# Coefficients of the expert rows made pick by pick, and VectorE's share added one pick behind the dot

**Profiler page.** One profiled execution on the slowest core, in us unless ns is written; L12 is line 12 of the kernel. 1 busy time (PEld: TensorE's weight loads), 2 busy tenths in 40 slices (PEclk: granted clock), 3 DMA queues, 4 the chain that ended last, 5 costly groups with the idle time before them and its releaser, 6 DMA issues.

```text
span 1669.4 us, 13152 instructions
## 1 busy us (share of the span) xinstructions
PE 1305.7 (78%) x3884; PEld 651.4 (39%) x3884; DVE 1151.1 (69%) x2442; ACT 504.0 (30%) x1449; POOL 612.5 (37%) x523
## 2 busy tenths in 40 slices
PE   8998987888975887788886589779798546677654
PEld 4554733434732433333562244344374212222221
DVE  2217699755688767765679866775569888866666
ACT  2313233422233324422223313442323223332222
POOL 0002234432344333333334533333335444455551
PEclk9999998998998888899898799989899888888897
DMA  7987899999999999999999999999999999999995
GB/s 275 404 335 298 348 407 419 420 421 421 412 421 422 421 422 422 421 421 422 393 421 421 422 421 420 422 379 416 422 419 415 422 421 422 420 423 422 422 422 234
DMA packets 95313, 672.39 MB, mean 403 GB/s; under 512 B 12398, under 2 KB 12426, under 8 KB 14090
## 3 DMA queue, kind: packets, MB, share of 16 engines
q0 software_dynamic: 73728, 536.90, 77.9%
q1 hardware_dynamic: 21472, 134.63, 20.0%
q10 hardware_dynamic: 42, 0.03, 0.0%
HBM read 670.48 MB, written 1.05 MB: 402 GB/s over the span
## 4 chain that ended last, share of the span: by engine, by line
DMA 42%; PE 27%; DVE 19%; issue 6%; ACT 4%; POOL 2%; SPq 0%; DVEq 0%; POOLq 0%; ACTq 0%
DMA uv_ring<-in_peer_uv,ids 42%; PE ps L593 11%; PE ps L413 10%; DVE uv_ring L1293 7%; DVE h L1305 4%; PE ps L549 3%; PE ps L508 2%; POOL uv_ring L389 2%; ACT diag L885 1%; ACT coef L875 1%; PE ps L419 1%; ACT probs L803 1%; DVE pair_i L1190 1%; DVE pair_i L1193 1%; PE ps L499 1%
## 5 line engine op out<-in xcount | busy, mean ns | idle before, releaser
L593 PE MATMUL ps<-uv_ring,diag 128*128 128x512 f32 x1488 | 788.9, 678 | 314.3 <-ACT diag L885 297.5
L389 POOL DMA_INDIRECT uv_ring<-in_peer_uv,ids x512 | 611.1, 1193 | 1028.4 <-PE ps L593 610.3
L1293 DVE SCALAR_TENSOR_TENSOR uv_ring<-xf,uv_ring 128x1024 f32<-128x1024 f32 x512 | 623.0, 1224 | 334.0 <-DMA uv_ring<-in_peer_uv,ids 327.7
L593 PEld LDWEIGHTS ps<-uv_ring,diag 128*128 128x128 f32 x1488 | 305.0, 215 | 747.3 <-ACT diag L885 371.3
L871 ACT ACTIVATE acts<-dots 128x2 f32<-128x2 f32 x256 | 52.1, 203 | 932.6 <-DVE uv_ring L1293 932.4
L413 PE MATMUL ps<-w_ring,xT 128*128 128x512 f32 (+1 forms) x576 | 245.4, 581 | 4.3 <-ACT xT L828 4.3
L1305 DVE SCALAR_TENSOR_TENSOR h<-uv_ring,coef,h 128x1024 f32<-128x1024 f32 x140 | 179.6, 1283 | 34.5 <-ACT coef L875 34.2
L413 PEld LDWEIGHTS ps<-w_ring,xT 128*128 128x128 f32 x576 | 111.6, 196 | 133.2 <-issue 124.7
L885 ACT ACTIVATE diag<-ident,coef 128x128 f32<-128x128 f32 x372 | 135.8, 396 | 9.7 <-PE ps L593 1.7
L875 ACT ACTIVATE coef<-acts,gates 128x1 f32<-128x1 f32 x512 | 122.9, 287 | 8.4
L549 PEld LDWEIGHTS ps<-xT,w_ring 128*128 128x128 f32 x1024 | 116.7, 192 | 7.2 <-issue 5.9
(11 more groups left out here) (142 smaller groups left out, 702.5 us busy)
## 6 DMA issues: line engine op xcount, KB each, us to landing
w_ring<-in_w_halves SPq DMA_DIRECT2D x112, 1024.0 KB, 9.2
uv_ring<-in_w_halves SPq DMA_DIRECT2D x8, 1024.0 KB, 9.2
uv_ring<-in_peer_uv,ids POOLq DMA_INDIRECT x512, 14.9
w_ring<-in_w_halves SPq DMA_DIRECT2D x8, 512.0 KB, 9.4
keysT<-in_keys_t SPq DMA_DIRECT2D x2, 1024.0 KB, 11.0
h<-in_x SPq DMA_DIRECT2D x2, 512.0 KB, 7.1
out_trunk<-xf SPq DMA_DIRECT2D x2, 512.0 KB, 5.2
w_spT<-in_w_spatial_t SPq DMA_DIRECT2D x2, 128.0 KB, 11.7
```

The costliest lines, as they stand in the source:

```text
L389: pool.indirect_dma_start(out=uv_ring[:, n % RING, :, :].rearrange("p t d -> p (t d)"), out_offset=None, in_=peer_uv, in_offset=bass.Indir ...
L593: mm = pe.matmul(acc[:, j * BANK:(j + 1) * BANK], diag[:, i % DIAGS, :], uv_ring[:, n % RING, 1, j * BANK:(j + 1) * BANK], start=(c == 1), ...
L1293: vec.scalar_tensor_tensor(out=row, in0=xf[n // PICKS % BLOCKS][:, :], scalar=1.0, in1=row, op0=ALU.mult, op1=ALU.mult, accum_out=dots[:, ...
```

**Old kernel.**

- time, median of 3 runs: 1671.67 us (1670.52 to 1672.11)
- profiled execution: 1671.23 us, span 1669.4 us
- TensorE busy: 1305.7 us (78%)
- VectorE busy: 1151.1 us (69%)
- ScalarE busy: 504.0 us (30%)
- GpSimd busy: 612.5 us (37%)
- moved by DMA: 672.39 MB, mean 403 GB/s
- gathers (software queue): 536.90 MB, 77.9% of the engines' time
- longest share of the chain that ended last: DMA 42%, PE 27%, VectorE 19%

**Computes.**

```python
def block(args):                       # xt: tokens, et: experts (128 for each token), gt: gates
    xt, et, gt = args
    u = jnp.take(u_tab, et, axis=0)
    h = jax.nn.gelu(jnp.einsum('td,tkd->tk', xt, u), approximate=False)
    v = jnp.take(v_tab, et, axis=0)
    return jnp.einsum('tk,tkd->td', gt * h, v)
...
for l in range(DEPTH):
    ...
    h = h + merged @ w_out[l]
    h = h + peer(rms_norm(h, norm_ffn_g[l]), ...)
return rms_norm(h, final_norm_g)
```

**Change tried.** Two constants change. With `GROUP` 1, the loop of `gelus` has one Gelu, one product and at most one scaled tile for each pick, behind a wait for that pick's dot alone, and one step of `coef_ready` for each pick; the waits of VectorE's `v_pick` count picks in place of pairs. With `BEHIND` 1, VectorE issues the addition of pick n after the dot of pick n + 1, in place of n + 2. `take_acc`, which adds PSUM into `h` ahead of the last dot of a step, then waits for VectorE's additions up to one pick later. The ring, the order of the gathers and TensorE's program (5 picks behind) stay.

```diff
-GROUP = 2
+GROUP = 1
 SHARE = 4
 GROUPS = PICKS // GROUP
 TOTAL = STEPS * PICKS
 RING = 9
 LAG = 5
-BEHIND = 2
+BEHIND = 1
 DIAGS = 4
 RECENT = 16
 ROW = 256
```

**Forecast.** The prediction took the DMA engines to bound the kernel where the change acts. From 1671.7 us it took 1.3 us at the end and 0.9 us in short dips, giving 1669.5 us, range 1664 to 1674.5.

**Outcome.** The edit hardly moved the run time (-0.32%).

| | before | after |
|---|---|---|
| time, median of 9 runs | 1671.67 us (1669.05 to 1673.35) | 1666.04 us (1664.80 to 1667.19) |
| profiled execution | 1671.23 us, span 1669.4 us | 1665.75 us, span 1664.0 us |
| ScalarE busy | 504.0 us | 594.0 us |
| VectorE busy | 1151.1 us | 1151.3 us |
| gather, issue to landing, median | 14.9 us | 17.1 us |

The change makes the kernel 5.6 us faster: ratio 0.9968, 95% interval 0.9960 to 0.9977.

What follows compares the result with a forecast made beforehand.

Steps and rivals of the forecast that it cites:

- the likeliest case: Whole kernel: time stays within 0.2% of the kernel before, chance 0.57.
- the slow start: From 100 to 200 us, 312 GB/s, some 26 us lost: hangs on routing and weights, which stay, so no gain.
- earlier releases of slots: Ring slots once gathers run at 421 GB/s: one more gather queued and a longer wait there, no faster queue.
- short dips of the rate: Dips after the start, as 375 GB/s at 1110 to 1120 us, worth some 11 us: about 1 us filled, 0.9 summed.
- The cost on ScalarE: 256 more Gelu instructions at 203 ns, 52 us more on ScalarE, off the path as it waits 932 us for dots.
- The end: Behind the last dot: two additions left of three (4.07 us), pick 125's moving ahead; saves about 1.3 us.
- The feared loss: Between picks: ScalarE held by softmax and evictions, five late coefficients each costing 1.23 us, giving 1678 us; slower by over 0.2%: 0.15.

**Why the prediction was right in its direction and short in its size.**

**Forecast.** 1669.5 us, 2.2 us less than before, with no change beyond 0.2% as the likeliest case (0.57) and faster by more at 0.28. Measured were 1666.04 us, 5.6 us less, or 0.32% by the ratio. The time lay inside the range of 1664 to 1674.5 us, but the case forecast as likeliest did not come. That it lay inside is owed to the width of the range: the largest term of the gain stood in no sum.

**The main cause is one wait near the start, and the forecast ruled that stretch out.** It said that the slow start (312 GB/s from 100 to 200 us) hangs on routing and weights, which stay, and put it at nothing. In fact a coefficient was part of it. A pick is one expert of every token: a gather, a dot on VectorE, a coefficient on ScalarE, an addition on TensorE or VectorE. TensorE's program had the matmuls of pick 2 ahead of a query projection. In a pair, pick 2 waited for the dot of pick 3, which VectorE made only behind a layer norm, at 164.4 us; so the projection started at 170.3 us. Made singly, pick 2 let it start at 167.2 us, and what hangs on it (the eviction of the projection at 174.6 in place of 177.7 us, the addition of pick 4 at 177.5 in place of 180.8 us) came 3.1 to 3.3 us sooner, and with them GpSimd's next gather, issued at 178.4 in place of 181.5 us behind a slot that TensorE gives free. With picks 2 and 3 alone made singly the kernel took 1667.37 us beside 1671.36 us, 4.0 us less; with every pick single and VectorE one behind, except that picks 2 and 3 were a pair, it took 1669.53 us. So this one wait is worth 3.5 to 4 us of the 5.6 (4.0 by the first of these kernels; 3.5 by the second, as 1669.53 - 1666.04), with some 1.5 us of noise to each side. The gain outlives the start because the gathers are bound by the DMA rate afterwards: what the queue has moved by 200 us (1.3 MB more, or 3.1 us at 421 GB/s) it need not move later, and the last dot of the run started 4.1 us sooner, at 1653.2 in place of 1657.3 us.

The Trainium skill states in "TensorE: Matmul & The Clock Gate", section "The mechanism", that matmuls start and end in the order of the program, without reordering. The trace agrees: in the kernel after the projection began at 167.2 us, and in the kernel before only at 170.34 us, as the matmuls of pick 2 (166.82 us, 3.69 us long, with ends that are modelled) drained.

**The forecast that earlier releases of slots do not help while the queue is full fits the runs.** With the whole change gathers lay in the queue 17.1 in place of 14.9 us, and the rate stayed at 421 GB/s. All picks singly with VectorE two behind took 1667.16 us, 0.2 us less than picks 2 and 3 alone (1.0 us less by the ratios, 0.9973 and 0.9979, whose intervals overlap). The forecast also put 0.9 us (about 1 us in its words) on short dips of the rate that slots released sooner would fill. Whether they came cannot be told from noise: the changed kernel without the single picks 2 and 3 gained 1.8 us (0.3 to 3.3 by its interval), of which 1.3 are the end.

The Trainium skill states in "DMA: Bandwidth & Descriptors", section "Where 436 GB/s comes from", a ceiling of 435 GB/s at the ports of the on-chip memory. The 421 GB/s of this trace lie just under it. The same section of the Trainium skill gives some 358 GB/s as the HBM limit of one core, half of what it gives for the stack that two cores share, and says that it binds transfers between HBM and the on-chip memory. In this trace, of a core that runs alone, the rate passes it, and the measurement decides.

**The cost on ScalarE was off the path, as forecast.** Gelu of one column took 202 ns beside 203 for two, so 256 more of them cost 51 us, as the 52 us of the forecast. That was not the whole cost: the 512 products of a Gelu with its gate, no longer back to back in twos, took 28 us more and the scaled tiles 14 us, and ScalarE's busy time rose by 90 us. It went into the 932 us of waiting for dots.

The Trainium skill states in "ScalarE: Activation LUTs", section "What ACT_TABLE_LOAD costs", that an ACTIVATE with immediate scale and bias takes 186 ns and 0.833 ns for each element, and some 93 ns more for each operand read from a pointer. By an estimate from these figures of the Trainium skill, Gelu of one element would take 187 ns and the product with its gate 280 ns. The trace has 202 and 295 ns, each 15 ns more, and agrees in the 93 ns between them and in that one column less saves about 1 ns.

**The end was right in mechanism and size.** Behind the last dot stood two additions of 2.68 us in place of three of 4.07, and the distance from that dot to the end of the span shrank from 12.1 to 10.8 us, the 1.3 us forecast. All picks singly with VectorE still two behind had the three additions of 4.07 us back, and gained 4.2 us in place of 5.6, a difference of the right size but within the noise.

**The feared loss did not come with single picks, and a loss is real with pairs.** The forecast's way to 1678 us was that ScalarE, held by other work, answers VectorE too late. With the whole change VectorE waited for coefficients 42.9 us in all in place of 34.2, without loss. But with one pick behind alone and pairs kept, it waited 156.8 us in 132 places and the kernel took 1683.13 us, 11.8 us more. There it was for the most part not other work on ScalarE: the addition of the first pick of a pair stood directly behind the dot of the second, on which its coefficient hangs. Most of the loss lies between 200 and 350 us, where the queue was no longer full: VectorE was busy for 126.0 us, waited 17.1 us for coefficients, and the rate fell from 416 to 387 GB/s. The forecast priced neither half alone; they are not two independent gains, as the second is one only with the first.

**What to carry to other kernels.**

In a run bound by transfers, look at the stretch before the queue fills: here one wait of 3.1 us removed there gave 3.5 to 4 us, and the same wait removed some 250 times more, with the queue full, gave nothing that stands clear of the noise. Pairing two items makes the first wait for whatever the second waits for; look for the pair that straddles other work (here a layer norm) and for what stands behind it in an in-order engine's program. When a change has two constants, ask whether the one is payable without the other: the addition next to its dot needs a coefficient that does not wait for a neighbour.

**What the runs showed that I had not expected.**

The clock granted to TensorE in the stretch around the first picks differed between kernels and made the same work shorter or longer there: from 160 to 170 us its mean was 0.50 before, 0.68 after, 0.83 with picks 2 and 3 alone single (the matmuls of pick 2 in 1.98 us) and 0.79 with all but these (its projection took 8.50 in place of 7.31 us). Full speed is the level of 2.4 GHz and half the level of 1.2 GHz; ahead of the half level, TensorE had been idle for 3.15 us in the kernel before. Such a pause did not always bring it: with all but picks 2 and 3 single, TensorE was idle for 3.38 us and then made its four matmuls in 1.98 us, and fell to the half level only behind the next pause, of 4.20 us. These differences, up to 1.7 us, are as large as some of the terms above, which is why the single wait is given as 3.5 to 4 us and not closer.
